# Queries, keys and values projected as token rows from the un-normalised input, in a two-layer encoder trunk

### What is the reference?

```python
h = rmsnorm(x, attn_norm_g[layer])              # x * rsqrt(mean(x*x) + 1e-6) * g
z = h @ w_in[layer]                             # (256, 1024) @ (1024, 6400)
za, zbq, zbk, zbv, zc, zg = jnp.split(z, SPLITS, axis=-1)
y_a = conv_mixer(za, ...)                       # GLU, depthwise conv of 31 taps, layernorm, silu, projection
ob = window_attention(zbq.reshape(1, 256, 8, 64), zbk.reshape(1, 256, 2, 64), zbv.reshape(1, 256, 2, 64), ...)
y_b = ob @ wb_w_out[layer]
cq, ck, cv = jnp.split(zc, 3, axis=-1)          # 512 columns each, 8 heads of 64
oc = neighbourhood_attention(cq, ck, cv, ...)
y_c = oc @ na_w_out[layer]
# both attentions: q = rmsnorm(q, qn_g) and k = rmsnorm(k, kn_g) per head of 64, scores * 64 ** -0.5,
# relative bias, softmax, product with v
g = jax.nn.sigmoid(zg + gate_b[layer]).reshape(1, 256, 3, 1024)
merged = g[:, :, 0] * y_a + g[:, :, 1] * y_b + g[:, :, 2] * y_c
x = x + merged @ w_o[layer]
hf = rmsnorm(x, ffn_norm_g[layer])
x = x + (swiglu(hf, w1, w3, w2) if layer == 0 else moe_swiglu(hf, ...))   # 8 experts, top 2
```

### What was edited?

The blocks bkv, bq, cv, cq and ck are now all projected with tokens on the partitions, from the same un-normalised input as g and a. ScalarE multiplies by the token's norm where it takes the result from the accumulation bank. The sums of squares per head are reductions along the row on VectorE, k is normalised as rows, and TensorE transposes q and k afterwards; ScalarE copies them back and applies the gain to k there. cv is projected ahead of cq. The norm step that makes h runs one quarter at a time between later blocks, and the turn, scale and apply steps of the attention stand in the middle of blocks. The convolution's fourth channel tile starts later, since its buffer holds the spread norm until then, and its taps are shared out anew.

```diff
     w = [("g", "w_in", 0, 8, 512, 512), ("a", "w_in", 0, 8, 0, 512), ("bkv", "w_in", 0, 8, 1536, 256),
-         ("bq", "w_in", 0, 8, 1024, 512), ("cq", "w_in", 0, 8, 1792, 512), ("ck", "w_in", 0, 8, 2304, 512),
-         ("cv", "w_in", 0, 8, 2816, 512)]
+         ("bq", "w_in", 0, 8, 1024, 512), ("cv", "w_in", 0, 8, 2816, 512), ("cq", "w_in", 0, 8, 1792, 512),
+         ("ck", "w_in", 0, 8, 2304, 512)]
...
     first += (sums + do("quart2", "g") + do("sumsq0", "rms1") + do("roots", "rms1") + do("quart3", "g")
-              + do("spread", "rms1") + do("rb", "rms1") + do("scaled", "g") + do("quart0", "a") + do("norm", "rms1")
-              + do("quart1", "a") + do("evac", "g") + (do("tables", "t5") if l == 0 else []) + do("quart2", "a")
+              + do("spread", "rms1") + do("rb", "rms1") + do("scaled", "g") + do("quart0", "a") + do("quart1", "a") + do("evac", "g") + (do("tables", "t5") if l == 0 else []) + do("quart2", "a")
               + do("quart3", "a") + do("evac", "a"))
     if l == 0:
         last = (do("lift0", "rms2") + do("square0", "rms2") + blk("wo1") + do("lift1", "rms2") + do("square1", "rms2")
@@ -182,14 +181,26 @@
     else:
         last = (do("quart0", "wo1") + do("quart1", "wo1") + do("token0", "rms2") + do("quart2", "wo1") + do("quart3", "wo1")
                 + do("ahead", "w1") + do("evac", "wo1"))
-    return (first + blk("bkv") + do("half0", "bq") + do("sums", "bks") + do("roots", "bks") + do("half1", "bq")
-            + do("spread", "bks") + do("evac", "bq") + do("norm", "bks") + do("quart0", "cq") + do("sums", "bqs") + do("roots", "bqs")
-            + attend(0) + do("quart1", "cq") + do("quart2", "cq") + do("scale", 0) + do("quart3", "cq") + do("evac", "cq")
-            + nxt(0) + blk("ck", *do("sums", "cqs"), *do("roots", "cqs"), *apply(0))
-            + nxt(1) + blk("cv", *do("sums", "cks"), *do("roots", "cks"), *apply(1))
-            + do("spread", "cks") + do("norm", "cks") + nxt(2) + blk("gB0", *apply(2)) + nxt(3) + blk("gB1", *apply(3))
-            + nxt(4) + blk("B0", *apply(4)) + blk("B1") + nxt(5) + blk("gC0", *apply(5))
-            + nxt(6) + blk("gC1", *apply(6)) + nxt(7) + blk("gA0", *apply(7)) + blk("C0")
+    q = lambda n, *i: [(f"quart{x}", (l, n)) for x in i]
+    norm = lambda i: do(f"norm{i}", "rms1")
+    reach = lambda g: do("scale", g) + do("turn", g) + (attend(g + 1) if g < 7 else [])
+    put = lambda g: do("apply", g)
+
+    return (first + blk("bkv")
+            + q("bq", 0) + do("reduce", "bks") + do("roots", "bks") + q("bq", 1) + do("knorm", "bks") + q("bq", 2)
+            + do("qturn", "bkv") + q("bq", 3) + do("evac", "bq")
+            + q("cv", 0) + do("qturn", "bq") + do("reduce", "bqs") + do("roots", "bqs") + q("cv", 1) + attend(0) + q("cv", 2)
+            + norm(0) + q("cv", 3) + do("evac", "cv")
+            + q("cq", 0, 1) + reach(0) + q("cq", 2) + norm(1) + q("cq", 3) + do("evac", "cq")
+            + q("ck", 0) + put(0) + q("ck", 1) + reach(1) + q("ck", 2) + do("qturn", "cq") + do("reduce", "cqs")
+            + do("roots", "cqs") + norm(2) + q("ck", 3) + norm(3) + do("evac", "ck")
+            + q("gB0", 0) + put(1) + do("reduce", "cks") + do("roots", "cks") + q("gB0", 1) + reach(2) + do("knorm", "cks")
+            + q("gB0", 2) + do("qturn", "ck") + q("gB0", 3) + do("evac", "gB0")
+            + q("gB1", 0) + put(2) + q("gB1", 1) + reach(3) + q("gB1", 2, 3) + do("evac", "gB1")
+            + put(3) + blk("B0") + reach(4) + do("half0", "B1") + put(4) + do("half1", "B1") + do("evac", "B1")
+            + q("gC0", 0, 1) + reach(5) + q("gC0", 2, 3) + do("evac", "gC0")
+            + q("gC1", 0) + put(5) + q("gC1", 1) + reach(6) + q("gC1", 2, 3) + do("evac", "gC1")
+            + q("gA0", 0) + put(6) + q("gA0", 1) + reach(7) + q("gA0", 2, 3) + put(7) + do("evac", "gA0") + blk("C0")
...
-CONV_TAPS = {"bq": (4, 4, 4, 4), "cq": (3, 3, 3, 3), "ck": (2, 2, 2, 2), "cv": (2, 2, 2, 2), "gB0": (2, 2, 2, 2),
-             "gB1": (2, 2, 2, 2), "B0": (1, 2), "B1": (1, 2), "gC0": (3, 3, 3, 3), "gC1": (3, 3, 3, 3), "gA0": (2, 2, 3, 3)}
+CONV_TAPS = {"bq": (3, 3, 3, 3), "cv": (2, 2, 2, 2), "cq": (2, 2, 2, 2), "ck": (2, 2, 2, 2), "gB0": (2, 2, 2, 2),
+             "gB1": (3, 3, 3, 3), "B0": (2, 2), "B1": (2, 2), "gC0": (3, 3, 3, 3), "gC1": (3, 3, 3, 3), "gA0": (3, 3, 3, 3)}
 SCORES_TAPS = 3
+TILE3_FROM = 16
+
+
+def tap_order():
+
+    lead = [(j, m) for j in range(TILE3_FROM) for m in range(3)]
+    rest = [(j, m) for j in range(TILE3_FROM, TAPS) for m in range(3)]
+    both = [x for pair in zip(rest, [(j, 3) for j in range(TAPS)]) for x in pair]
+    return lead + both + rest[TAPS:]
+
+
+TAP_ORDER = tap_order()
...
-            def norm(key):
-                for i in range(4):
-                    h_ready.wait(sc, key + (i,))
-                    h_hi.fire(sc.activation(hhi[:, i * 512:(i + 1) * 512], merged[:, i * 512:(i + 1) * 512], ACT.Copy),
-                              key + (i,))
+            def norm(key, i):
+                h_ready.wait(sc, key + (i,))
+                h_hi.fire(sc.activation(hhi[:, i * 512:(i + 1) * 512], merged[:, i * 512:(i + 1) * 512], ACT.Copy), key + (i,))
 
             def rms_spread(key):
 
                 aux_done.wait(sc, (key[0], key[1] + "'0"))
                 rb_ready.fire(sc.activation(rms_of[key], auxbank((key[0], key[1] + "'0"))[:, 0:S], ACT.Copy), key)
+
+            def token_rms(t):
+                return stat[:, ROWS["rms1"][0] + t:ROWS["rms1"][0] + t + 1]
...
                 if name in ("bq", "cq", "ck"):
                     base = Q[name] * S
 
-                    aux_done.wait(sc, (l, {"bq": "bks'0", "cq": "bqs", "ck": "cqs"}[name]))
+                    reduced.wait(sc, (l, {"bq": "bks", "cq": "bqs", "ck": "cqs"}[name]))
                     for i, b in enumerate((b0, b1)):
-                        sc.activation(qk[:, base + i * 512:base + (i + 1) * 512], b[:], ACT.Copy)
-                        ins = sc.activation(sq[:, i * 512:(i + 1) * 512], b[:], ACT.Square)
+                        sc.activation(qk[:, base + i * 512:base + (i + 1) * 512], b[:], ACT.Copy, scale=token_rms(i))
+                    for i, b in enumerate((b0, b1)):
+                        ins = sc.activation(sq[:, i * 512:(i + 1) * 512], b[:], ACT.Square, scale=token_rms(i))
                     act_evac.fire(ins, key)
                 elif name == "bkv":
                     if l:
                         pv_done.wait(sc, (l - 1, 15))
                     else:
                         sc.wait_ge(ext_written, 16)
-                    sc.activation(tile(qk, Q["bk"]), b0[:, 0:S], ACT.Copy)
-                    sc.activation(sq[:, 0:S], b0[:, 0:S], ACT.Square)
-                    act_evac.fire(sc.activation(vB[:, :], b1[:, 0:S], ACT.Copy), key)
+                    root.wait(sc, (l, "rms1"))
+                    base = Q["bk"] * S
+                    for t, b in enumerate((b0, b1)):
+                        sc.activation(sq[:, t * P:(t + 1) * P], b[:, 0:P], ACT.Square, scale=token_rms(t))
+                        sc.activation(qk[:, base + t * P:base + (t + 1) * P], b[:, 0:P], ACT.Copy, scale=token_rms(t))
+                        ins = sc.activation(vB[:, t * P:(t + 1) * P], b[:, P:2 * P], ACT.Copy, scale=token_rms(t))
+                    act_evac.fire(ins, key)
                 elif name == "cv":
-                    sc.activation(vC[:, 0:512], b0[:], ACT.Copy)
-                    act_evac.fire(sc.activation(vC[:, 512:1024], b1[:], ACT.Copy), key)
+                    sc.activation(vC[:, 0:512], b0[:], ACT.Copy, scale=token_rms(0))
+                    act_evac.fire(sc.activation(vC[:, 512:1024], b1[:], ACT.Copy, scale=token_rms(1)), key)
...
+            def turned_rows_out(key):
+
+                l, name = key
+                base, n = rows_of(name)
+                q_turned.wait(sc, key)
+                for i, b in enumerate(turn_banks(key)):
+                    w = min(n - 2 * i, 2) * S
+                    dst = qk[:, base + i * 512:base + i * 512 + w]
+                    if name in ("bkv", "ck"):
+                        c = 80 + 2 * l + (name == "ck")
+                        ins = sc.activation(dst, b[:, 0:w], ACT.Copy, scale=stat[:, c:c + 1])
+                    else:
+                        ins = sc.activation(dst, b[:, 0:w], ACT.Copy)
+                q_ready.fire(ins, key)
...
-            def k_norm(l, name, first, n):
-
-                aux_done.wait(dv, (l, name))
-                v = qk[:, first * S:(first + n) * S]
-                g = gain[:, 2 * l + (name[0] == "c"):2 * l + (name[0] == "c") + 1]
-                normed.fire(dv.scalar_tensor_tensor(v, v, g, auxbank((l, name))[:, 0:n * S], ALU.mult, ALU.mult), (l, name))
+            def row_sum(key):
+
+                l, name = key
+                o, w = ROWS[name]
+                act_evac.wait(dv, (l, ROWS_OF[name]))
+                reduced.fire(dv.tensor_reduce(stat[:, o:o + w], sq[:, 0:w * HD].rearrange("p (n f) -> p n f", f=HD), AX.X, ALU.add), key)
```

(129 more changed lines are left out.)

5 lines of the change are left out of this document (2 added, 3 removed).

### What did one profiled run look like?

The page is one execution under the profiler, slowest core; times in us unless marked ns, Lnnn a source line. Parts: engine busy times, 40 slices in busy tenths (PEclk is TensorE's granted clock), DMA queues, the critical chain, the costliest instruction groups (busy, mean ns, idle before and its releaser), DMA issues.

```text
span 1662.9 us, 26574 instructions
## 1 busy us (share of the span) xinstructions
PE 1650.2 (99%) x9548; PEld 1442.0 (87%) x9548; DVE 1401.7 (84%) x1655; ACT 1206.7 (73%) x1513; POOL 80.5 (5%) x105
## 2 busy tenths in 40 slices
PE   8999999999999999999999999999999999999998
PEld 8989998889999999988888888888888888888886
DVE  7898876455689896799999899999999999899997
ACT  5687665444557875588888888888888887888885
POOL 0231000000003100040000000000000000000010
PEclk9999999999999999999999999999999999999999
DMA  8659555555555545499999999999999999999995
GB/s 295 208 182 382 162 177 178 191 189 178 177 159 152 157 145 165 144 368 405 377 386 387 368 397 374 357 408 385 351 411 371 369 407 370 370 400 360 389 405 219
DMA packets 163439, 493.66 MB, mean 297 GB/s; under 512 B 8624, under 2 KB 13024, under 8 KB 163360
## 3 DMA queue, kind: packets, MB, share of 16 engines
q1 hardware_dynamic: 156672, 471.28, 76.9%
q0 software_dynamic: 6576, 21.23, 4.0%
q10 hardware_dynamic: 112, 0.08, 0.0%
HBM read 475.23 MB, written 17.32 MB: 296 GB/s over the span
## 4 chain that ended last, share of the span: by engine, by line
PE 96%; DVE 2%; ACT 1%; DMA 1%; issue 0%; SPq 0%; ACTq 0%
PE bank L1493 30%; PE bank L1495 29%; PE bank L1494 29%; PE bank L1824 1%; PE bank L1649 1%; PE bank L1680 1%; DVE wlo L974 1%; PE bank L1665 1%; PE bank L1618 1%; DMA raw<-in_w_in 1%; PE bank L1635 0%; PE bank L1812 0%; PE bank L1602 0%; PE bank L1697 0%; DVE big L1024 0%
## 5 line engine op out<-in xcount | busy, mean ns | idle before, releaser
L974 DVE TENSOR_TENSOR wlo<-raw,whi 128x1024 fp32r<-128x1024 f32 x878 | 1046.6, 1222 | 193.9 <-ACT whi L643 113.0
L811 ACT ACTIVATE whi<-raw 128x1024 fp32r<-128x1024 f32 x672 | 706.7, 1062 | 152.7 <-PE bank L1495 149.4
L1493 PE MATMUL bank<-whi,act 128*128 128x512 f32 (+1 forms) x1536 | 598.6, 390 | 0.5 <-DVE wlo L974 0.3
L1495 PE MATMUL bank<-whi,act 128*128 128x512 f32 (+1 forms) x1536 | 594.9, 387 | 0.0
L1494 PE MATMUL bank<-wlo,act 128*128 128x512 f32 (+1 forms) x1536 | 594.4, 387 | 0.0
L1495 PEld LDWEIGHTS bank<-whi,act 128*128 128x128 f32 x1536 | 288.5, 188 | 59.3
L1493 PEld LDWEIGHTS bank<-whi,act 128*128 128x128 f32 x1536 | 288.6, 188 | 58.9 <-DVE wlo L974 1.8
L1494 PEld LDWEIGHTS bank<-wlo,act 128*128 128x128 f32 x1536 | 288.7, 188 | 57.2
L643 ACT ACTIVATE whi<-raw 128x1024 fp32r<-128x1024 f32 x206 | 214.8, 1057 | 105.7 <-PE bank L1495 103.7
L1493 PE MATMUL bank<-hhi,whi 128*128 128x256 f32 x896 | 257.9, 288 | 0.0
L1494 PE MATMUL bank<-hlo,whi 128*128 128x256 f32 x896 | 253.3, 283 | 0.0
(11 more groups left out here) (214 smaller groups left out, 1075.5 us busy)
## 6 DMA issues: line engine op xcount, KB each, us to landing
raw<-in_moe_w SPq DMA_DIRECT2D x336, 1024.0 KB, 8.1
raw<-in_w_in SPq DMA_DIRECT2D x49, 1024.0 KB, 5.2
raw<-in_ffn_w SPq DMA_DIRECT2D x33, 1024.0 KB, 5.1
slot_rows<-zero POOLq DMA_DIRECT2D x9, 1024.0 KB, 18.5
raw<-in_w_o SPq DMA_DIRECT2D x8, 1024.0 KB, 5.1
raw<-in_wb_w_out SPq DMA_DIRECT2D x4, 1024.0 KB, 5.0
raw<-in_na_w_out SPq DMA_DIRECT2D x4, 1024.0 KB, 6.2
raw<-in_conv_w_out SPq DMA_DIRECT2D x4, 1024.0 KB, 5.0
```

What stands on the lines that cost most here:

```text
L811: sc.activation(whi[:, s * PIECE:(s + 1) * PIECE], raw[:, r:r + PIECE], ACT.Copy).then_inc(hi_ready, 1)
L974: dv.tensor_tensor(wlo[:, w], raw[:, r:r + PIECE], whi[:, w].bitcast(F32), ALU.subtract).then_inc(lo_ready, 1)
L1493: pe.matmul(out, ahi, bhi, start=first, stop=False, skip_group_check=True)
L1495: return pe.matmul(out, alo, bhi, start=False, stop=last, skip_group_check=True)
```

### How long did it take before?

| what | value |
|---|---|
| median of three runs | 1667.8 us (1666.79 to 1667.83) |
| the profiled execution's own time | 1664.92 us |
| its span in the trace | 1662.9 us |
| TensorE matmuls busy | 1650.2 us, 99% |
| TensorE weight loads busy | 1442.0 us, 87% |
| VectorE busy | 1401.7 us, 84% |
| ScalarE busy | 1206.7 us, 73% |
| GpSimd busy | 80.5 us, 5% |
| granted TensorE clock, mean | 0.999 of full |
| chain of work that ended last | TensorE 96%, VectorE 2%, ScalarE 1%, DMA 1% |

### What was expected?

TensorE was taken to bound the two mixer layers. Removed matmuls and reshaped projections less added transposes take 17.8 us off it, 3 us is given back for late splits and rows: 1653 us, 1647 to 1663 in 8 of 10 cases.

### What happened to the run time?

Run time went up by 3.2%.

The changed kernel takes 1720.05 us (median of four runs, 1719.29 to 1721.02) against 1667.82 us for the kernel before, a ratio of 1.0315 (95% interval 1.0297 to 1.0333). It is 52 us slower.

What follows compares the result with a forecast made beforehand.

Steps and rivals of the forecast that it cites:

- TensorE bounds the two mixer layers: After the first projections TensorE is busy 30.00 of 30 us, so every instruction saved there shortens the end if weight splits arrive in time.
- the k and v block: Projection bkv: from three matmuls of 256 and six of 128 columns to six of 256; 4.8 us saved in all.
- the head sums and spreads by matmul: Both layers, removed from TensorE: head sums by matmul 10.8 us, spreads of the k norms 4.4 us.
- The full sum of 17.8 us: TensorE's net saving: 10.8 head sums, 4.4 spreads, 3.5 and 4.8 projections, less 5.7 for added transposes.
- I take off 3 us for weight splits and turned rows that come late: Allowance of 3 us against the saving, most of it in single TensorE waits of under a microsecond.
- VectorE's share would go to nearly all: In its fullest stretch VectorE gains row reductions and h's normalisation; its share goes from some 92% to nearly all.
- The way to a slower end that was named: VectorE bounds from bq to gB1, TensorE waits about 11 us a layer, ending at 1672 us; slower had 0.07.
- ScalarE has room for the added copies: ScalarE was expected to take the copies the change adds; no size was given.

### Why was the prediction wrong?

The forecast was 1653 us with a range to 1663; 1720.05 us were measured.

- **What bounds the kernel.** "TensorE bounds the two mixer layers" was right for the kernel before (busy 30.00 of 30 us), and so were the terms of matmuls taken off as far as the trace shows them: the k and v block fell from 8.21 to 5.76 us a layer, where 2.4 us were forecast, and the head sums and spreads by matmul (10.8 and 4.4 us) are gone. The full sum of 17.8 us that was to come off TensorE could not be measured by itself, since the clock hides it; reckoned at full clock, as below, TensorE's work fell by about 14 us, an estimate.
- **The step that failed** is "I take off 3 us for weight splits and turned rows that come late", most of it in waits of under a microsecond. TensorE's idle time rose by 55.3 us, from 12.7 to 68.0: 41.9 us before turns (transposes) of the attention's probabilities, 11.4 before turns of q and k rows, 1.5 before a projection that needed a bank. In layer 0 the three long turns waited 5.9, 4.1 and 10.7 us and the k rows 4.5. Late weight splits, which I had in mind first, are 1.0 us.
- **The reason given for it**, that VectorE's share would go to nearly all, was wrong in kind. VectorE was busy for 99.70 of 130 us (45 to 175 us of the span), less than the 117.07 before, and with 32 convolution taps a layer moved out of the blocks cv, cq, ck and gB0 the kernel took 1722.66 us, no less. The way to a slower end that was named, VectorE as the bound and splits late at every block with 1672 us, is not what happened. "ScalarE has room for the added copies" was true of its share, 62% in that stretch, and yet the 41.9 us of waits before turns end on its scaling.
- **The main cause** is that ScalarE and VectorE work their lists in order and now hand work to each other on the way to TensorE's next instruction. In the longest wait of TensorE, 10.68 us in layer 0, ScalarE was busy for 7.01 us and VectorE for 6.95, each idle for the rest behind the other. The cost has two parts of about equal size. The first is the row form. Before, TensorE itself made the sums of squares out of what ScalarE had emptied, and q and k came back to it only for the scores. Now a block of q or k is emptied by ScalarE, for the sums reduced by VectorE and rooted by ScalarE, k then multiplied by VectorE, turned by TensorE and copied back by ScalarE, before scores can start and before the next block may use the bank. With q and k as channels in the new order, and the norm of h in block a, the kernel took 1669.15 us and waited 1.7 us for turns of probabilities; with the same places but the row form (and the taps shared out for it) a single execution took 1692.76 and waited 18.4. That is 24 us for the form, in this order.
- **The other part** is the norm of h in quarters between cv and ck. With it back in block a the kernel fell from 1720.05 to 1692.76 us (a single execution), 27.3 us. A quarter is 0.8 us for the product and 0.7 us for the remainder on VectorE, but it left ScalarE idle for up to 2.9 us, right ahead of the emptying of a block. From 1669 us of old form and new order, 24 us for the form and 27 for the norm's place lead to 1720. The parts are not independent: with the scaling of the probabilities already moved ahead, the norm's move brought 18.6 us (1711.75 to 1693.2). The row form is what makes this place of the norm possible, since before it q and k needed h.
- **Given back by the clock.** TensorE's busy time fell by 0.3 us with 428 fewer instructions. After each of the four long waits of a layer it works for some us at the lower clock. Windows around the longest wait of layer 0, ahead of its third turn (us, then busy us by engine, the clock as a share of full, and the DMA's share and GB/s):

```profile
core 0: us, PE busy (x) PEld busy (x) DVE busy (x) ACT busy (x) POOL busy (x), PEclk, DMA share, GB/s
116.00:120.00 4.00, 2.66 (x23) 2.45 (x21) 3.74 (x7) 1.12 (x3) 0.00 (x0) 1.00 0.01 4
120.00:124.00 4.00, 0.00 (x0) 0.00 (x0) 1.44 (x2) 3.17 (x6) 0.00 (x0) 0.63 0.00 0
124.00:128.00 4.00, 0.00 (x0) 0.00 (x0) 2.93 (x7) 1.56 (x4) 0.00 (x0) 0.50 0.66 212
128.00:132.00 4.00, 2.66 (x12) 2.25 (x14) 1.74 (x3) 2.54 (x7) 0.00 (x0) 0.50 0.13 50
132.00:136.00 4.00, 4.00 (x25) 3.27 (x22) 2.52 (x5) 2.17 (x2) 1.38 (x3) 0.67 0.03 6
```

The clock goes from its upper level (2.4 GHz) to its lower one (1.2) while TensorE is idle, and is back within 132 to 136 us, after work had begun again at 129.34. Busy time times missing share of the clock, added over the six windows of 4 us behind the waits of layer 0 (80 to 84, 100 to 104, 128 to 136 and 140 to 148 us), is 7.1 us, 14 us for two layers (an estimate, as layer 1 has the same waits), which is most of the 17.5 us between the forecast fall in busy time and the measured one. The Trainium skill, page "TensorE: Matmul & The Clock Gate", Part 1, says that "the default state is throttled, and activity releases the throttle"; the trace agrees, with 0.50 in the idle window from 124 to 128 us.
- **What stays open.** The waits are not the work of one step. Moving the scaling of the probabilities ahead gave 8.3 us, moving the norm of h back 27.3, both 26.9; normalising the k rows ahead of the scores gave 5.7 more and moving products with v 0.6 more. At 1687 us the waits stood before gB0 and gB1 for copies of turned rows, in ScalarE's list behind exponentials that wait for VectorE, and there VectorE had no gap. Taps moved away were tried only in the changed kernel, not in this one. No order was found in which the row form is faster; with cv behind ck it came to 1679.75 us. Whether one exists was not tried further.

### What carries over to other kernels?

When a step moves from the bounding engine to others, price the way back as well as the work: write down the hand-offs between the last matmul and the next instruction of TensorE that needs the result, and what else stands in each engine's list at those places. Engines that are 62% (ScalarE) and 77% (VectorE) busy, as here from 45 to 175 us, can still be late by 10 us, since part of their idle time lies in waits for one another. If moving the late step only moves the wait to the next one, as here with the scaling, look at the length of the whole chain: here the better orders of the row form stayed at 1679.75 us or more, and the old form in the new order took 1669.15.

### What did the runs show of the hardware?

A long wait can cost more than its length. The wait of 4.11 us before the turn at 100.34 us ended with the clock still read at 1.00 in its own window (96 to 100), and the next one (100 to 104), 3.66 us of it busy, ran at 0.57; eight transposes took 1.83 us there and take 1.09 at full clock. A wait of 1.13 us, at 52.56, was followed by matmul steps of 0.23 us as before it.

An engine does not pass over an instruction that waits. In the kernel with scale, norm, normalised k and products with v all moved earlier, ScalarE was idle for 5.02 us while the copy of turned rows, 1.05 us long and ready since 94.81 us, stood in its list behind exponentials and started at 101.94. The Trainium skill, page "TensorE: Matmul & The Clock Gate", calls the queues of ScalarE and VectorE strict FIFO ("Architectural detail"); the trace agrees.
